# First and third normalisation of a decoder step: square and residual sums on GpSimd, and the square sums' bank taken behind the last tile's products

**Profile.** One profiled execution on the slowest core, in us unless ns is written; L12 is line 12 of the kernel. 1 busy time (PEld: TensorE's weight loads), 2 busy tenths in 40 slices (PEclk: granted clock), 3 DMA queues, 4 the chain that ended last, 5 costly groups with the idle time before them and its releaser, 6 DMA issues.

```text
span 1533.2 us, 24167 instructions
## 1 busy us (share of the span) xinstructions
PE 1494.4 (97%) x8496; PEld 1293.5 (84%) x8496; DVE 1267.8 (83%) x1538; ACT 1105.9 (72%) x1399; POOL 43.6 (3%) x66
## 2 busy tenths in 40 slices
PE   8999999999899899999999999999999999999997
PEld 8889899998788778888888888888888888888786
DVE  5636766756856879999999999999999999999997
ACT  6437644445756668788788788888788788788786
POOL 1000000000001000000000000000000000000000
PEclk9999999999999999999999999999999999999999
DMA  9442755673545369999999999999999999999992
GB/s 369 139 147 87 216 192 172 227 270 115 224 148 182 130 248 365 395 378 386 378 387 379 365 391 386 368 383 382 374 382 368 380 383 374 376 384 370 398 368 100
DMA packets 57172, 462.54 MB, mean 302 GB/s; under 512 B 7320, under 2 KB 7568, under 8 KB 25104
## 3 DMA queue, kind: packets, MB, share of 16 engines
q1 hardware_dynamic: 49344, 425.38, 71.9%
q0 software_dynamic: 5840, 26.91, 5.4%
q10 hardware_dynamic: 1920, 9.35, 1.5%
HBM read 446.24 MB, written 16.98 MB: 302 GB/s over the span
## 4 chain that ended last, share of the span: by engine, by line
PE 90%; DVE 5%; ACT 2%; issue 1%; DMA 0%; SPq 0%; DVEq 0%; POOL 0%; ACTq 0%
PE bank L620 27%; PE bank L622 27%; PE bank L621 27%; PE bank L1308 2%; PE bank L778 1%; ACT whi L1423 1%; DVE wlo L2012 1%; DMA m<-in_m 0%; PE bank L615 0%; DVE arena L2430 0%; ACT X L1625 0%; ACT high L1624 0%; DVE wlo L2707 0%; PE bank L1269 0%; PE bank L1278 0%
## 5 line engine op out<-in xcount | busy, mean ns | idle before, releaser
L2707 DVE TENSOR_TENSOR wlo<-ring,whi 128x1024 fp32r<-128x1024 f32 x672 | 804.9, 1223 | 64.9 <-ACT whi L1909 28.6
L1909 ACT ACTIVATE whi<-ring 128x1024 fp32r<-128x1024 f32 x672 | 711.2, 1065 | 165.6 <-PE bank L622 157.4
L620 PE MATMUL bank<-whi,high 128*128 128x512 f32 x1344 | 530.9, 395 | 1.2 <-DVE low L2799 0.8
L622 PE MATMUL bank<-whi,low 128*128 128x512 f32 x1344 | 524.1, 390 | 0.0
L621 PE MATMUL bank<-wlo,high 128*128 128x512 f32 x1344 | 523.4, 389 | 0.0
L620 PEld LDWEIGHTS bank<-whi,high 128*128 128x128 f32 x1344 | 252.4, 188 | 53.8 <-DVE wlo L2707 2.5
L622 PEld LDWEIGHTS bank<-whi,low 128*128 128x128 f32 x1344 | 252.2, 188 | 53.6
L621 PEld LDWEIGHTS bank<-wlo,high 128*128 128x128 f32 x1344 | 252.6, 188 | 49.9
L620 PE MATMUL bank<-high,whi 128*128 128x264 f32 x928 | 270.3, 291 | 7.8 <-issue 3.5
L621 PE MATMUL bank<-low,whi 128*128 128x264 f32 x928 | 264.4, 285 | 0.0
L622 PE MATMUL bank<-high,wlo 128*128 128x264 f32 x928 | 264.2, 285 | 0.0
(11 more groups left out here) (415 smaller groups left out, 1054.2 us busy)
## 6 DMA issues: line engine op xcount, KB each, us to landing
ring<-in_w_moe SPq DMA_DIRECT2D x224, 1536.0 KB, 8.7
ring<-in_w_in SPq DMA_DIRECT2D x24, 1024.0 KB, 5.1
ring<-in_w SPq DMA_DIRECT2D x22, 1024.0 KB, 4.8
ring<-in_w SPq DMA_DIRECT2D x7, 1536.0 KB, 7.5
ring<-in_w_out SPq DMA_DIRECT2D x4, 1536.0 KB, 6.7
state<-in_state ACTq DMA_DIRECT2D x1, 4096.0 KB, 14.6
arena<-vrows POOLq DMA_DIRECT2D x8, 512.0 KB, 6.0
o_Cs<-state POOLq DMA_DIRECT2D x1, 4096.0 KB, 12.5
```

What stands on the lines that cost most here:

```text
L620: pe.matmul(out, xh, wh, start=start, stop=False)
L622: return pe.matmul(out, xl, wh, start=False, stop=stop)
L1909: A_(whi[:, g % NSPLIT, :], ring[:, s % RING, (g % 3) * D:(g % 3 + 1) * D], ACT.Copy).then_inc(whi_ready, 1)
L2707: V.tensor_tensor(wlo[:, g % NSPLIT, :], ring[:, s % RING, (g % 3) * D:(g % 3 + 1) * D], whi[:, g % NSPLIT, :].bitcast(F32), ALU.subtract) ...
```

**Old kernel.**

| | us |
|---|---|
| median of 3 runs | 1536.15 |
| lowest and highest | 1533.97, 1541.21 |
| the profiled execution, its own time | 1535.06 |
| span of its records | 1533.2 |

**Reference program.**

```python
def _layernorm(x, g, b):
    xf = x.astype(F32)
    mu = jnp.mean(xf, -1, keepdims=True)
    var = jnp.mean(jnp.square(xf - mu), -1, keepdims=True)
    return ((xf - mu) * lax.rsqrt(var + EPS) * g.astype(F32) + b.astype(F32)).astype(x.dtype)
...
            mix, hg_new, gla_new = _even_mixer(...)               # ends in  y @ w_out_even
            x = _layernorm(ALPHA * x + mix, p['ln1_g'][layer], p['ln1_b'][layer])    # the first
            ffn = _swiglu(...)
...
            mix, C_new, n_new, m_new, conv_new = _odd_mixer(...)  # ends in  y @ w_out_odd
            x = _layernorm(ALPHA * x + mix, p['ln1_g'][layer], p['ln1_b'][layer])    # the third
            ffn = _moe(...)
```

**Change tried.** GpSimd adds up squares and residuals in place of VectorE (`residual_sums`). It sums the residuals in `nm`, with `SQ[6:8]` as scratch, so ScalarE writes squares 6 and 7 only after GpSimd's first sum of residuals. TensorE takes the banks of both sums, and adds the summed residuals, behind the last tile's products. On VectorE the split of one weight tile moves behind the first normalisation's last residual, and one sample state's update moves from between the third normalisation's tiles to behind that normalisation. The semaphore `lgi_ready` is merged into `rows_ready`, which makes room for GpSimd's own.

```diff
@@ out_projection (TensorE)
                 out = job(tiles[g][2])[:, 0:N]
-                open_sums(n)
-                open_square_sums(n)
                 pe.wait_ge(low_ready, g + 1)
...
                     mm = split_product(out, whi[:, g % NSPLIT, w], wlo[:, g % NSPLIT, w], hi[:, c, :], lo[:, c, :],
                                        i == 0, i == KD - 1)
-                    if i == 5:
-                        pe.wait_ge(dsum_ready, n // 2 + 1)
-                        pe.matmul(bank[J[("mean", n)] % 8][:, 0:N], ones, SQ[:, 7, :], start=True, stop=False)
                 done(mm)
+                open_sums(n)
+                pe.wait_ge(dsum_ready, n + 2)
+                pe.matmul(bank[J[("mean", n)] % 8][:, 0:N], ones, nm[:], start=True, stop=False)
+                done(centred_sum(n, 7))
+                open_square_sums(n)
                 pe.wait_ge(sqsum_ready, n + 1)
                 pe.matmul(bank[J[("var", n)] % 8][:, 0:N], ones, SQ[:, 0, :], start=True, stop=False)
-                done(centred_sum(n, 7))
                 done(square_sum_of(n, 7, stop=True))
@@ square (ScalarE)
+                if k >= 6 and n != 1:
+                    act.wait_ge(dsum_ready, n + 1)
                 A_(SQ[:, k, :], R[:, k, :], ACT.Square).then_inc(sq_ready, 1)
@@ out_tile (VectorE; last_squares, sum_to_fifth and sum_to_sixth are gone)
-                if k == 5:
-                    sum_to_fifth(n)
-                if k == 6:
-                    sum_to_sixth(n)
-                    first_squares(n)
-                    own.settle(more_squares(n))
-                    last_squares(n)
-
-            for k in range(KD - 1):
+
+            for k in range(KD - 2):
                 out_tile(0, k, g=TOUT0 + NSPLIT + k)
-            out_tile(0, 7)
+            out_tile(0, 6)
+            out_tile(0, 7, g=T13 + 2)
             layernorm(0, T13 + 3)
@@ third normalisation (VectorE)
-            for k in range(NSPLIT, KD - 1):
+            for k in range(NSPLIT, KD - 2):
                 out_tile(2, k, state=(k - 2, 0, MH))
+            out_tile(2, 6)
             out_tile(2, 7)
             layernorm(2)
-            for b in range(5, NS):
+            for b in range(4, NS):
                 new_sample_state(b, 0, MH)
@@ GpSimd
+            def residual_sums(n):
+
+                pool.wait_ge(sq_ready, max(squares_at(n, k) for k in range(4)))
+                sums.start(Pv.tensor_tensor(SQ[:, 0:2, :], SQ[:, 0:2, :], SQ[:, 2:4, :], ALU.add))
+                pool.wait_ge(r_ready, KD * n + 6)
+                sums.settle(Pv.tensor_tensor(SQ[:, 6:8, :], R[:, 2:4, :], R[:, 4:6, :], ALU.add))
+                Pv.tensor_tensor(nm[:], SQ[:, 6, :], SQ[:, 7, :], ALU.add).then_inc(dsum_ready, 1)
+                pool.wait_ge(sq_ready, squares_at(n, 5))
+                sums.settle(Pv.tensor_tensor(SQ[:, 0:2, :], SQ[:, 0:2, :], SQ[:, 4:6, :], ALU.add))
+                sums.settle(Pv.tensor_tensor(SQ[:, 0, :], SQ[:, 0, :], SQ[:, 1, :], ALU.add))
+                pool.wait_ge(r_ready, KD * n + 7)
+                pool.wait_ge(dsum_ready, n + 1)
+                Pv.tensor_tensor(nm[:], nm[:], R[:, 6, :], ALU.add).then_inc(dsum_ready, 1)
+                pool.wait_ge(sq_ready, squares_at(n, 6))
+                Pv.tensor_tensor(SQ[:, 0, :], SQ[:, 0, :], SQ[:, 6, :], ALU.add).then_inc(sqsum_ready, 1)
...
             pool.wait_ge(vrow_stored, 16)
+            residual_sums(0)
             pool.wait_ge(psum_ready, J[("mix", 0, KD - 1)] + 1)
...
                 pool.dma_start(vb1[b], bc(vrows[b:b + 1], [P, D])).then_inc(vb1_loaded[b], 16)
+            residual_sums(2)
             pool.wait_ge(cnew_ready, NS)
```

More of the change, by code:

```diff
@@ L351, in decoder_step @@
         bank_free = [sem(f"bank_free{b}") for b in range(8)]
-        act_own, dve_own = sem("act_own"), sem("dve_own")
+        act_own, dve_own, pool_own = sem("act_own"), sem("dve_own"), sem("pool_own")
         q_zeroed = sem("q_zeroed")
@@ L370, in decoder_step @@
         tap_ready, sg_ready, qk_ready, og_ready = sem("tap_ready"), sem("sg_ready"), sem("qk_ready"), sem("og_ready")
-        lgi_ready, lga_ready, rows_ready, exprow_ready = (sem("lgi_ready"), sem("lga_ready"), sem("rows_ready"),
+        lga_ready, rows_ready, exprow_ready = (sem("lga_ready"), sem("rows_ready"),
                                                           sem("exprow_ready"))
@@ L1043, in row_columns @@
             def row_columns():
-                pe.wait_ge(rows_ready, 1)
+                pe.wait_ge(rows_ready, 2)
                 out = job("acol")
@@ L1787, in _ @@
             tap(IN1[4])
-            act.wait_ge(lgi_ready, 1)
+            act.wait_ge(rows_ready, 1)
             own.settle(A_(rows[:, 2, :], rows[:, 1, :], ACT.Abs))
@@ L1794, in _ @@
             take_turned_values1(0)
-            act.wait_ge(rows_ready, 1)
+            act.wait_ge(rows_ready, 2)
             own.start(A_(enrow, rows[:, 4, 0:NP_], ACT.Exp, scale=-1.0))
@@ L2275, in more_squares @@
                 return V.tensor_tensor(SQ[:, 0:2, :], SQ[:, 0:2, :], SQ[:, 4:6, :], ALU.add)
[L2277 to L2292, removed]
             def less_mean(n, k):
@@ L2588, in start_rows @@
                 own.settle(V.tensor_scalar(rows[:, 1, :], rows[:, 1, :], bgate[:, 1:2], None, ALU.add))
-                dve.nop().then_inc(lgi_ready, 1)
+                dve.nop().then_inc(rows_ready, 1)
                 own.settle(V.tensor_scalar(rows[:, 3, :], rows[:, 1, :], 0.0, None, ALU.min))
@@ L2946, in _ @@
                 .then_inc(base_stored, 16)
+            sums = Own(pool, pool_own)
+            def residual_sums(n):
[12 more added lines that the diff above has]
+                Pv.tensor_tensor(SQ[:, 0, :], SQ[:, 0, :], SQ[:, 6, :], ALU.add).then_inc(sqsum_ready, 1)
             n = 0
@@ L2970, in _ @@
                 pool.dma_start(A["o_convs"], us[:, :, 1:4, :].rearrange("p j r b -> p j (r b)")).then_inc(stored1, 16)
-                pool.wait_ge(rows_ready, 1)
+                pool.wait_ge(rows_ready, 2)
                 pool.dma_start(A["o_m"], rows[:, 4, NP_ - 1:N]).then_inc(stored1, 16)
```

**Predicted.** TensorE was taken to set the pace until tile 6, then wait on VectorE; -2.7 - 5.2 + 1.9 = -6.0 us, taken as 5.5, gave likeliest 1530.6 us, 1526.5 to 1536.5 in 8 of 10.

**After the run.** Change in run time: +0.31%.

The kernel became slower: 1541.55 us (1540.51 to 1544.32, 8 runs) against 1536.68 us (1533.97 to 1541.33, 8 runs) for the kernel before, a ratio of 1.0031 with a 95% interval of 1.0019 to 1.0042. That is 4.9 us more, where 5.5 to 6 us less were forecast.

A forecast was written before the change was run, and what follows sets the result against it.

The forecast's parts named there:

- forecast sum of -2.7 - 5.2 + 1.9 us: Layer 0's output projection wins 2.7 us, layer 1's 5.2, the moved update costs 1.9: -6.0 us, taken as 5.5.
- The square sums' bank: Last tile's products in both output projections: taking the bank behind them starts the last residual 2.7 and 5.7 us earlier.
- The six adds behind residual 5: GpSimd, both normalisations: 4.0 us by 1.33 ns per column; hidden in layer 0, taking back about 0.5 us in layer 1.
- The page's ratio for a two-input f32 add: Trainium skill's elementwise accounting for GpSimd: 4497 ns for 2048 columns, by which the six adds take about 4.6 us plus overheads.
- The moved update: One sample state's update behind the third normalisation, where VectorE's routing waits for it: 1.88 us, paid in full.
- The strongest way to slower: GpSimd adds at 9.3 ns per column need 19.6 us; both normalisations start about 10 us late, 1558 us; slower: chance 0.05.

**Why the prediction was wrong.**

The change made the kernel 4.9 us slower (1541.55 against 1536.68 us, ratio 1.0031, 1.0019 to 1.0042), where 5.5 us less were forecast. The main cause of the miss is what the adds cost that moved to GpSimd: they took nearly all that the two normalisations should have won. With these adds cut to 8 of 264 columns, which leaves out most of both sums, the kernel took 1534.10 us, by the ratios 2.3 us less than before and 7.1 us less than after the full change. What then made the kernel slower, and not only no faster, is one sample state's update of VectorE, moved to behind the third normalisation, with the half clock of TensorE behind it: from the third normalisation's variance to the first expert's product it took 31.93 us instead of 27.48. Made alone in the kernel before, that move cost 4.2 us in this stretch and made the kernel slower by a ratio of 1.0040 (1.0027 to 1.0053).

Set against the forecast sum of -2.7 - 5.2 + 1.9 us, the traces have -0.8 us from residual 5 (VectorE's sum for the sixth of the 8 tiles, numbered from 0) to the variance in the first normalisation, 0.0 in the third, and +4.45 behind it. So 7.1 us of the miss lie in the normalisations and 2.6 behind them.

- **The square sums' bank, taken ahead of the last tile's products, holds TensorE back; without that the last residual (residual 7) starts 2.7 and 5.7 us earlier.** The mechanism was right. In the first normalisation residual 7 came 2.72 us earlier behind residual 5. In the third it came 2.97 us earlier, and 5.72 us earlier once GpSimd's adds were cut to 8 of 264 columns.
- **The six adds behind residual 5 cost GpSimd 4.0 us; they hide in layer 0 (the first normalisation) and take back 0.5 us in layer 1 (the third).** This is the step that failed most. It priced them by a slope between adds of 4 and 16 columns (1.33 ns per column), and as if VectorE did not notice. Undisturbed, 528 columns took 1.30 to 1.32 us and 264 took 0.74, together 5.72 us. Beside VectorE it came to more: a 264-column add took 1.62 and 1.77 us beside splits of weight tiles, one split took 1.84 instead of 1.23 us, and one state update 4.71 instead of 1.67. In the first normalisation the last add ended 1.96 us behind residual 7. In the third TensorE's first sum started 7.71 us behind residual 5, instead of 4.14 with adds of 8 columns. So the first normalisation won 0.83 us instead of 2.7, and the third nothing instead of 5.2. With the adds on 8 columns they won 2.4 and 5.3, near what the forecast had without the adds.
- **How much of that is GpSimd's own time and how much the contention is not settled.** With the adds of the third normalisation held back until the state update was done, the update took 1.68 us, but the last add ended 8.25 us behind the start of residual 5, as after the full change (8.26). Started at once and left alone, they would by their 5.72 us have ended some 2 us earlier; that is an estimate, and no run shows it.
- The Trainium skill (GPSIMD Engine Reference, Specifications) says that GpSimd shares its SBUF interfaces with VectorE and contends with VectorE instructions that have two SBUF inputs; the trace agrees, since the stretched operations (the state update, the split) are of that kind. The page's ratio for a two-input f32 add (section Elementwise, about 2 to 1 against VectorE) agrees too: 1.32 against 0.70 us for 528 columns.
- **The moved update costs 1.9 us, paid in full, since the routing waits for it.** The wait was the right one, the size was not: 4.2 to 4.8 us in the four traces that have the move and no idle products added. The routing's first VectorE operation did come one update later (1.89 us). Then TensorE stood 3.20 us instead of 1.32 for it, and its granted clock was 0.50 (1.2 GHz) through most of 553 to 562 us, so that the routing's products took 9.05 us instead of 5.92. With idle products on TensorE across this wait and the one ahead of the sums, the clock stayed at 1.00, this stretch took 28.44 us, the stretch from residual 5 to the variance 1.9 us less, and the kernel 1537.53 us (ratio to before 1.0010), 3 to 4 us less than after the change.
- **A new wait of TensorE had no term in the sum.** In the third normalisation the wait of 3.45 us ahead of the last products became one of 3.68 us ahead of the four sums, for GpSimd's adds. In the kernel before, the products behind the old wait ran in part at half clock (granted clock 0.67 and 0.76 in the two stretches from 526 to 532 us); now the sums did (0.50 from 532 to 535 us, 0.54 from 535 to 538). Residual 7 to variance took 4.71 us instead of 1.73, which gave back the 2.97 us that the residual had won. Some 1.9 of that is the clock, by the run with idle products; the rest is the wait for the adds, with sums that now all stand behind residual 7.
- **The strongest way to slower** (GpSimd at 9.3 ns per column, both normalisations 10 us late) was not what happened: the adds ran at 2.5 to 2.8 ns per column undisturbed, and the loss came from behind the normalisation.

Not settled: the distances add up to 3.6 us of the 4.9; the rest lies in stretches that differ between executions. With the update put back in the full change the kernel took 1540.63 us, only about 1 us less: the third normalisation got 1.65 us longer, and the routing's clock was half for longer than in the kernel before after the same wait of 1.3 us. So the loss is not a plain sum of the two causes. After the same wait of 3.7 us ahead of the sums the clock was half through all of them after the full change, and full through the first half of them with the adds held back. What sets where such a stretch begins and how long it lasts is open.

**What to carry to other kernels.**

An engine that looks idle is not free: before adds go to GpSimd, price them at the size they will have, and ask which VectorE operations with two SBUF inputs run beside them, for here those were the ones that stretched. When work is moved out of a wait, look at what waits where it lands; here a wait of TensorE that grew from 1.3 to 3.2 us cost the wait and then 3.1 us in the products behind it at half clock. Idle products across an unavoidable wait are cheap to try: here they gave back 3 to 4 of 4.9 us.

**What was not expected of the hardware.**

- In the third normalisation VectorE suffered more than GpSimd from sharing: the four 128x256 operations of one state's update went from 1.67 to 4.71 us, while GpSimd's adds beside them took 1.32, 0.82, 1.51 and 0.80 us, close to their 1.32, 0.74, 1.30 and 0.74 us alone. The four went one to an add: they took 1.47, 0.97, 1.54 and 0.96 us, and each ended about 0.3 us behind the end of one add. Beside the splits of the first normalisation one add took 1.62 us with a split of 1.84, and another took 1.77 us with a split that kept its 1.23. Residual 7, which reads a PSUM bank, took 0.43 us with and without GpSimd.
- TensorE's clock can fall to 0.50 in the routing after a wait of 3.2 us and stay there while the engine is busy: in the kernel after it was 0.50 from 553 to 559 us with TensorE busy throughout.
